# Gate products of output tiles moved between pooled projection, box and pool products, and each head's first score moved ahead of the half projection

**Trace summary.** One profiled execution on the slowest core, in us unless ns is written; L12 is line 12 of the kernel. 1 busy time (PEld: TensorE's weight loads), 2 busy tenths in 40 slices (PEclk: granted clock), 3 DMA queues, 4 the chain that ended last, 5 costly groups with the idle time before them and its releaser, 6 DMA issues.

```text
span 2028.0 us, 29108 instructions
## 1 busy us (share of the span) xinstructions
PE 1950.9 (96%) x9838; PEld 1643.0 (81%) x9838; DVE 1271.8 (63%) x2059; ACT 794.7 (39%) x1073; POOL 72.4 (4%) x142
## 2 busy tenths in 40 slices
PE   7999999989999999999999989999998999889998
PEld 2888888868887787788888868888886887889997
DVE  3666575657665475657576665756758678465556
ACT  2422322336554323442222344222234576446444
POOL 0000000000000000001000000000000000000000
PEclk8999999989999999999999989999998999999999
DMA  7345454423113243245445424544543333445554
GB/s 303 104 157 185 134 183 159 155 94 104 63 63 110 82 140 119 94 134 205 137 155 177 155 83 146 170 160 142 194 141 114 104 104 110 147 154 168 185 181 150
DMA packets 78661, 287.34 MB, mean 142 GB/s; under 512 B 8768, under 2 KB 10048, under 8 KB 77824
## 3 DMA queue, kind: packets, MB, share of 16 engines
q1 hardware_dynamic: 58912, 212.89, 31.3%
q0 software_dynamic: 19392, 73.34, 10.9%
q10 hardware_dynamic: 288, 0.18, 0.0%
HBM read 285.34 MB, written 1.05 MB: 141 GB/s over the span
## 4 chain that ended last, share of the span: by engine, by line
PE 92%; DVE 3%; DMA 2%; issue 1%; ACT 1%; DVEq 0%; SPq 0%; ACTq 0%
PE bank L327 26%; PE bank L329 26%; PE bank L328 26%; PE bank L441 2%; PE bank L603 1%; DMA raw<-weights 1%; PE bank L489 1%; PE bank L490 1%; PE bank L491 1%; PE bank L368 1%; PE bank L369 1%; PE bank L370 1%; PE bank L560 1%; PE bank L336 1%; PE bank L358 1%
## 5 line engine op out<-in xcount | busy, mean ns | idle before, releaser
L327 PE MATMUL bank<-u_hi,w_hi 128*128 128x512 f32 (+1 forms) x1856 | 676.0, 364 | 0.0
L329 PE MATMUL bank<-u_hi,w_lo 128*128 128x512 f32 (+1 forms) x1856 | 666.3, 359 | 0.0
L328 PE MATMUL bank<-u_lo,w_hi 128*128 128x512 f32 (+1 forms) x1856 | 666.3, 359 | 0.0
L875 DVE TENSOR_TENSOR w_lo<-raw,w_hi 128x1024 fp32r<-128x1024 f32 x384 | 468.9, 1221 | 217.6 <-ACT w_hi L626 189.0
L626 ACT ACTIVATE w_hi<-raw 128x1024 fp32r<-128x1024 f32 x384 | 405.0, 1055 | 491.8 <-DMA raw<-weights 482.2
L329 PEld LDWEIGHTS bank<-u_hi,w_lo 128*128 128x128 f32 x1856 | 350.4, 189 | 52.1
L328 PEld LDWEIGHTS bank<-u_lo,w_hi 128*128 128x128 f32 x1856 | 350.7, 189 | 51.6 <-issue 1.0
L327 PEld LDWEIGHTS bank<-u_hi,w_hi 128*128 128x128 f32 x1856 | 350.7, 189 | 51.5 <-issue 1.0
L327 PE MATMUL bank<-hid_hi,w_hi 128*128 128x512 f32 (+1 forms) x832 | 298.5, 359 | 0.7 <-DVE w_lo L875 0.5
L329 PE MATMUL bank<-hid_hi,w_lo 128*128 128x512 f32 (+1 forms) x832 | 298.2, 358 | 0.0
L328 PE MATMUL bank<-hid_lo,w_hi 128*128 128x512 f32 (+1 forms) x832 | 298.2, 358 | 0.0
(11 more groups left out here) (147 smaller groups left out, 1471.2 us busy)
## 6 DMA issues: line engine op xcount, KB each, us to landing
raw<-weights SPq DMA_DIRECT2D x384, 512.0 KB, 3.5
ada_raw<-adaw POOLq DMA_DIRECT2D x128, 512.0 KB, 4.5
start_w<-weights SPq DMA_DIRECT2D x8, 1024.0 KB, 12.3
box<-box POOLq DMA_DIRECT2D x4, 1024.0 KB, 7.6
h<-resid SPq DMA_DIRECT2D x1, 2048.0 KB, 19.4
silu_c<-c POOLq DMA_DIRECT2D x1, 1024.0 KB, 5.0
out<-sig_a SPq DMA_DIRECT2D x8, 128.0 KB, 2.0
poolw<-poolw POOLq DMA_DIRECT2D x2, 256.0 KB, 9.4
```

Source lines behind the costliest of these rows:

```text
L327: pe.matmul(ps, w_hi[:, slot, k, :], hi(k), start=first, stop=False)
L328: pe.matmul(ps, w_hi[:, slot, k, :], lo(k), start=False, stop=False)
L329: mm = pe.matmul(ps, w_lo[:, slot, k, :], hi(k), start=False, stop=last)
L875: dve.tensor_tensor(view(w_lo, (j % RING) * UNIT, [1, UNIT]), raw[:, j % RING, :], view(w_hi, (j % RING) * UNIT, [1, UNIT]).bitcast(F32), ...
```

**Starting point.**

- time, median of 3: 2028.95 us (2028.07 to 2029.58)
- span of the profiled execution: 2028.0 us
- TensorE (PE) busy: 1950.9 us, 96%
- VectorE (DVE) busy: 1271.8 us, 63%
- ScalarE (ACT) busy: 794.7 us, 39%
- PE's share of the chain that ended last: 92%
- gate tile, first matmul to that of the next product: layer 0: 709.02 to 714.47 us; layer 1: 1749.52 to 1752.40 us
- granted clock of TensorE, 708 to 733 us and 1728 to 1760 us: 1.00 and 0.89
- low part of one weight unit (L875), mean: 1221 ns

**Computes.**

```python
def mixer(u, w_in, ..., need_out):
    proj = u @ w_in
    q, zf, zb, i, g, pv, ga, gb = jnp.split(proj, IN_SPLITS, axis=-1)
    o, s_f, s_b = hgrn2_bidir(q, i, zf, zb, lb_f, lb_b, s0_f, s0_b)   # 4 heads
    ...
    a = (on.reshape(b, n, HG_HEADS * HG_DV) * jax.nn.silu(g)).astype(u.dtype)
    p = pool_mixer(pv, pool_w, pool_scale, on_grid)   # box mean - x, then 128x128 products
    merged = jax.nn.sigmoid(ga) * (a @ w_a) + jax.nn.sigmoid(gb) * (p @ w_b)
    return merged @ w_out, s_f, s_b
```

**Change tried.** The first two gate products go to the places before the box products and between the box products and the head's spread. The pool products take banks 0, 3, 7 and 6, and only the one in bank 6 waits for the last head. From there on the branches of tile t come ahead of the gate product of tile t+2, and the last two branch products follow each other. The weight units are put in that order. ScalarE and VectorE get the splits and sigmoids in the new order. For heads 1 to 3 the first score stands ahead of the first half projection and not behind it.

```diff
+GATE_BANK = (5, 4)
+POOL_BANK = (0, 3, 7, 6)
 # TensorE, heads
+                        if piece == 0 and head:
+                            scan_step(layer, head, 0)
...
-                            scan_step(layer, head, piece)
+                            if piece or not head:
+                                scan_step(layer, head, piece)
 # TensorE, behind the heads
+                def gate_b(ps, slot, unit_wait):
+                    half(ps[:, 0:nt], slot, 0, ND, hi(nt), lo(nt), unit_wait, done=True)
+
+                gate_b(bank[GATE_BANK[0]], 0, unit + 1)
                 pe.wait_ge(s_box, 48 * (layer + 1))
                 pe.wait_ge(s_pvo, 2 * (layer + 1))
...
+                gate_b(bank[GATE_BANK[1]], 1, unit + 2)
                 head_spread(layer, NH - 1)
-                pe.wait_ge(s_head, n0 + NH)
+                pe.wait_ge(s_dout, (layer + 1) * NG)
+                pe.wait_ge(s_x1, n0 + NH)
                 for g in range(NG):
-                    pe.wait_ge(s_dout, layer * NG + g + 1)
-                    pe.matmul(bank[4 + g][:, 0:nt], poolw[:, g, :], dpool[:, g, 0:nt],
+                    if POOL_BANK[g] == 6:
+                        pe.wait_ge(s_head, n0 + NH)
+                    pe.matmul(bank[POOL_BANK[g]][:, 0:nt], poolw[:, g, :], dpool[:, g, 0:nt],
                               start=True, stop=True).then_inc(s_pmm, 1)
-                with pe.Fori(0, ND // 2) as i:
+                with pe.Fori(0, ND // 2 - 1) as i:
                     for b in range(2):
-                        pe.wait_ge(s_mg, i * 2 + (layer * ND + b + 1))
-                        half(bank[4 * b][:, 0:nt], 2 * b, 0, ND, hi(nt), lo(nt), i * 4 + (unit + 2 * b + 1), done=True)
...
+                        branches(i, b, 2 + 2 * b)
+                        pe.wait_ge(s_sgb, i * 2 + (layer * ND + b + 1))
+                        gate_b(bank[4 * b], 3 - 2 * b, i * 4 + (unit + 2 * b + 4))
+                for b in range(2):
+                    branches(ND // 2 - 1, b, 2 + b)
 # ScalarE, behind the copies of the pooled projection
+                split_next(base, None, AHEAD)
+                gate_b(bank[GATE_BANK[0]], 0, base + 1)
+                split_next(base, None, 1 + AHEAD)
                 for g in range(NG):
                     act.wait_ge(s_dmm, layer * NG + g + 1)
                     act.activation(dpool[:, g, 0:nt], bank[g][:, 0:nt], ACT.Copy).then_inc(s_dout, 1)
+                gate_b(bank[GATE_BANK[1]], 1, base + 2)
                 head_hi(layer, NH - 1, nt)
...
+                def gate_and_merged(i, b):
+                    split_next(base, i, 2 * b + 2 + AHEAD)
+                    act.wait_ge(s_mg, i * 2 + (layer * ND + b + 3))
+                    gate_b(bank[4 * b], b, i * 4 + (base + 2 * b + 4))
+                    merged_hi(i * 2 + b)
+                    split_next(base, i, 2 * b + 3 + AHEAD)
+                with act.Fori(0, ND // 2 - 1) as i:
+                    gate_and_merged(i, 0)
+                    gate_and_merged(i, 1)
+                split_next(base + 2 * ND - 4, None, 2 + AHEAD)
+                merged_hi(ND - 2)
+                split_next(base + 2 * ND - 4, None, 3 + AHEAD)
                 merged_hi(ND - 1)
 # VectorE
                 head_diag(n0 + NH - 1, nt)
+                split_lo(base, None, AHEAD)
+                split_lo(base, None, 1 + AHEAD)
                 head_gate(n0 + NH - 1, nt)
...
-                def merge_branches(i, b, before):
-                    split_lo(base, i, 2 * b + AHEAD)
+                def merge_branches(i, b, before, at, gate=True):
+                    split_lo(base, i, at + AHEAD)
                     if before is not None:
                         merged_lo(before)
-                    dve.wait_ge(s_used, i * 4 + (base + 2 * b + 2))
+                    dve.wait_ge(s_used, i * 4 + (base + at + 1))
...
-                    split_lo(base, i, 2 * b + AHEAD + 1)
+                    if gate:
+                        split_lo(base, i, at + 1 + AHEAD)
                     if b == 0 and layer == 0:
                         ada_pair(i, ada_at)
...
+                merge_branches(0, 0, None, 2)
+                merge_branches(0, 1, 0, 4)
+                with dve.Fori(1, ND // 2 - 1) as i:
+                    merge_branches(i, 0, i * 2 - 1, 2)
+                    merge_branches(i, 1, i * 2, 4)
+                last_two = ND // 2 - 1
+                merge_branches(last_two, 0, ND - 3, 2, False)
+                merge_branches(last_two, 1, ND - 2, 3, False)
                 merged_lo(ND - 1)
```

More of the change, by code:

```diff
@@ L569, in mixer, with branches @@
                               start=True, stop=True).then_inc(s_pmm, 1)
-                with pe.Fori(0, ND // 2) as i:
-                    for b in range(2):
-                        pe.wait_ge(s_mg, i * 2 + (layer * ND + b + 1))
-                        half(bank[4 * b][:, 0:nt], 2 * b, 0, ND, hi(nt), lo(nt), i * 4 + (unit + 2 * b + 1), done=True)
[L576 to L582, removed]
+                def branches(i, b, at):
+                    pe.wait_ge(s_mg, i * 2 + (layer * ND + b + 1))
+                    half(bank[4 * b + 1][:, 0:nt], at % RING, 0, 4, lambda k: a_hi[:, k, 0:nt],
+                         lambda k: a_lo[:, k, 0:nt], i * 4 + (unit + at + 1))
+                    if b == 0:
+                        pe.wait_ge(s_plo, (layer + 1) * NG)
+                    half(bank[4 * b + 2][:, 0:nt], at % RING, 4, 8, lambda k: p_hi[:, k - 4, 0:nt],
+                         lambda k: p_lo[:, k - 4, 0:nt], None, done=True)
@@ L802, in mixer, with gate_b @@
                 ins.then_inc(s_pvo, 1)
+                def gate_b(ps, b, unit_used):
+                    act.wait_ge(s_used, unit_used)
+                    act.activation(sig_b[:, b, 0:nt], ps[:, 0:nt], ACT.Sigmoid).then_inc(s_sgb, 1)
+                split_next(base, None, AHEAD)
+                gate_b(bank[GATE_BANK[0]], 0, base + 1)
+                split_next(base, None, 1 + AHEAD)
                 for g in range(NG):
@@ L809, in mixer @@
                     act.wait_ge(s_pmm, layer * NG + g + 1)
-                    act.activation(p_hi[:, g, 0:nt], bank[4 + g][:, 0:nt], ACT.Copy, scale=psc(g)).then_inc(s_phi, 1)
+                    act.activation(p_hi[:, g, 0:nt], bank[POOL_BANK[g]][:, 0:nt], ACT.Copy, scale=psc(g)
+                                   ).then_inc(s_phi, 1)
                 def merged_hi(d):
@@ L1200, in mixer @@
                     dve.wait_ge(s_phi, layer * NG + g + 1)
-                    dve.scalar_tensor_tensor(out=p_lo[:, g, 0:nt], in0=bank[4 + g][:, 0:nt], scalar=psc(g),
+                    dve.scalar_tensor_tensor(out=p_lo[:, g, 0:nt], in0=bank[POOL_BANK[g]][:, 0:nt], scalar=psc(g),
                                              in1=p_hi[:, g, 0:nt].bitcast(F32), op0=ALU.mult, op1=ALU.subtract
@@ L1353, in mixer_units @@
         branch = np.stack([m.reshape(4, P, ND, P).transpose(2, 1, 0, 3) for m in (wa[l], wb[l])], 2)
-        units.append(np.stack([wgb, branch.reshape(ND, P, UNIT)], 1).reshape(2 * ND, P, UNIT))
+        branch = branch.reshape(ND, P, UNIT)
+        units.append(wgb[0:2])
+        units.append(np.stack([branch[:ND - 2], wgb[2:]], 1).reshape(2 * ND - 4, P, UNIT))
+        units.append(branch[ND - 2:])
         units.append(columns(w_out[l]))
```

**Outcome.** The kernel needs nearly the same time, 0.33% less.

The changed kernel takes 2021.78 us (median of 7, 2018.57 to 2026.48) where the kernel before takes 2028.97 us beside it (2028.07 to 2030.02). The ratio is 0.9967, with a 95% interval of 0.9957 to 0.9976: 7 us faster, give or take 2. The profiled execution has a time of 2021.78 us and a span of 2020.1 us.

A forecast was written before the change was run, and what follows sets the result against it. TensorE, busy 96% of the span and carrying 92% of the chain of waits, was taken as the bound. Savings of 14.7 us less 6.9 us coming back gave net 7.8 us: 2021.0 us, range 2016.5 to 2025.5.

The forecast's parts named there:

- The two waits of layer 0 go, 4.9 us.: Between last head and branches, layer 0: TensorE's waits for pooled projection and last head's low part vanish, saving 4.9 us.
- In layer 1 the first wait shrinks to 1.3 us and the second goes, 4.3 us.: Layer 1, after the last head: pooled-projection wait falls from 4.18 to 1.3 us, low-part wait is covered; saves 4.3 us.
- The clock, 2.2 us in layer 1.: Layer 1 box products: TensorE's clock no longer falls in the long wait; 6.53 us becomes 4.29, saving 2.2 us.
- The earlier scores, 3.3 us: Heads: six of eight first steps get their score a half earlier, cutting about 3.3 of 7.2 us waiting on mixed operands.
- 6.9 us come back at the end of the branches, as waits for the last merges.: Before the output product: splits and modulation products precede last merges; 3.9 us more waiting in layer 1, some 3 in layer 0.
- The other side, 2033 us: Splits block ScalarE ahead of pooled evictions, some 4 us per layer; end waits reach 10; about 2033 us. Chance of slower: 0.04.

**Why the prediction was right in its total, and where its terms missed.**

The forecast was 2021.0 us within 2016.5 to 2025.5, and the measured median is 2021.78 us. The main cause is the one that was forecast. The gate products fill waits that TensorE had between the last head and the branches, and keep its clock up there; a part of that is lost again because the last merges on VectorE stand behind weight splits, and in layer 0 behind four modulation products too. The number that shows the first: waits of 2.76 and 2.17 us (layer 0) and 4.18 and 1.42 us (layer 1) became 0, 0, 2.07 and 0, and the box products went from 8.58 to 7.07 and from 6.53 to 3.69 us. The number that shows the second: with the last merges put ahead of the splits and modulation products the kernel took 2015.09 us where the changed one took 2021.72 on the same chip. The gates do not make the 7 us by themselves, though. With the gate products moved and the scores left where they were, the kernel took 2026.52 us beside 2028.41 before: 1.9 us less by the medians and 3.0 by the ratio of 0.9985 (0.9977 to 0.9994), where the forecast's terms for the gates come to 4.9 + 4.3 + 2.2 - 6.9 = 4.5.

- *The two waits of layer 0 go, 4.9 us.* Right: 2.76 + 2.17, neither is left.
- *In layer 1 the first wait shrinks to 1.3 us and the second goes, 4.3 us.* The second went; the first was 2.07 us and, in a second trace, 2.72. It ends with a weight unit that VectorE must split ahead of the copy of the pooled projection. When TensorE came 5.7 us earlier (the last head's totals began at 1723.18 and not at 1728.88 us), the high part of that unit came only 4.84 us earlier (1725.27 and not 1730.11). The same holds with the score moves alone, where this wait was 5.05 us and not the 4.18 of before.
- *The clock, 2.2 us in layer 1.* The mechanism was right and the size was off. The step took half of the 8.58 us of the 32 box products of layer 0 for the full speed of the 16 of layer 1. But those 32 had themselves run partly at half clock, behind a wait of 2.76 us. At full clock they take 7.07 us and the 16 take 3.69. The gain was 2.84 us in layer 1 and another 1.51 in layer 0 that was not in the sum.
- *The earlier scores, 3.3 us* (the first score of three of the four heads ahead of a half projection; the forecast gives no working for the size). The heads of layer 0 became 2.3 us shorter and those of layer 1 0.6 us and, in a second trace, 1.5: together 2.9 and 3.7. But with the score moves alone the kernel took 2028.19 us beside 2028.41, a ratio of 0.9994 (0.9985 to 1.0003): the time saved was spent again at the pooled projection, where 1.4 us more of slow clock and 0.9 us more of waiting showed in the trace. With the gates moved, the same score moves were worth 4.8 us (2026.52 without them, 2021.72 with them, by the medians). As a term of its own in a sum this step failed: its worth depends on the wait behind the heads. But 2.7 us of the 4.8 stand at the start of the program in the traces (413.8 and 411.1 us, see below), and the gap between 6.9 us together and 1.2 + 3.0 alone, by the ratios, lies within the intervals; so it is not shown that the two parts help each other.
- *6.9 us come back at the end of the branches, as waits for the last merges.* Waits appeared where they were forecast and for the reason that was given, but smaller: 2.33 us and not 3 in layer 0, and 2.03 + 0.32 + 1.40 us less the 0.95 of before, 2.8 and not 3.9, in layer 1. What the forecast left out came on top: behind these waits the granted clock fell to 0.66 over 5 us in each layer, about 1.6 us each. Together that is 8.3 us.
- *The other side, 2033 us, if weight splits hold up ScalarE ahead of the pooled copies and the end waits grow to 10* (its own terms add up to 2032.3). It did not come: the second wait of both layers is gone, the first of layer 1 is 2.07 us, and the end waits are 6.0 us.
- *Not foreseen at all:* the second FFN of layer 0 became 1.6 us longer. Its wait for the sum of squares is 3.82 us and not 2.85. In the changed kernel VectorE's last split there waits 0.88 us for ScalarE's high part, whose weight unit took 4.67 us to land. All four traces of kernels with the gates moved have 3.8 to 4.3 us there, and both without have 2.85. Why that unit lands later was not tried and stays open.

So the gain at the pooled projection was larger than forecast (2.76 + 2.17 + 1.51 = 6.4 us in layer 0, 2.11 + 1.42 + 2.84 = 6.4 in layer 1, 12.8 together, where 4.9 + 4.3 + 2.2 = 11.4 were forecast), and the loss was larger too. The misses on the two sides were largely of one kind, the clock, and that they offset each other was luck. These rows leave 12.8 - 8.3 = 4.5 us; the stages from the pool to the output product became only 1.9 and 1.3 us shorter in the traces, so 1.3 us of the difference are not placed. That the total came within 0.8 us of the forecast is luck in part as well: those 3.2 us and 2.9 us in the heads, less 1.6 in the second FFN, are 4.5, and most of the rest of the difference between these two traces stands at the start of the program.

Two things limit these sums. First, 2.3 us of the difference between the first two traces stand ahead of any line that was changed: TensorE reached the mixer of layer 0 at 413.4 us before and 411.1 after. The six traces of this study have 410.9 to 411.2 in three cases, the changed kernel twice and the one with only the scores moved, and 413.4 to 413.8 in the other three; the 32 small matmuls of the start took 3.73 us in the three and 5.6 to 5.7 in the others, at another clock. Whether that goes by kernel or by execution is open; if it goes by kernel, some 2.3 of the 7 us are no work of the gates or the scores. Second, the times of one kernel spread by 6 to 9 us on the chip of the experiments, so a single trace carries a stage to about 2 us at best, as the heads of layer 1 show (178.3 us in the kernel with only the gates moved, 176.1 before, with the same TensorE work).

Behind the last wait of layer 1, 1.40 us, matmuls of 256 columns in the output product start 0.21 us apart, and later 0.12 us apart. The granted clock is 0.66 over the 5 us that hold the slow ones and 1.00 over the next 5. The Trainium skill, in "TensorE: Matmul & The Clock Gate", Part 1, "What's actually happening", has two states of this clock, 1.2 GHz and 2.4 GHz; the trace agrees, with its two spacings. The same section of the Trainium skill says that the number of slow matmuls at a kernel's start differs from run to run, with the phase of the hardware's activity monitor. Here, in the middle of a kernel, two waits of one length differed in the same manner: 2.35 us was followed by a clock of 0.66 in the changed kernel and by 1.00 in the one with only the gates moved. That the phase is the reason here too is not shown.

**What to carry to other kernels.**

When independent products are moved into a gap, look at what they stood between: here they gave VectorE the time to merge, and the last tiles without them paid for it. On an engine that takes its work in order, as VectorE does here, put the work that the next product needs ahead of the work that prepares a later one; that order, with ScalarE's last high part moved in the same way, was worth 6.6 us here by the medians and 5.5 by the ratios. A gain ahead of a wait can be lost in it: with the score moves alone the heads of layer 0 were 2.2 us shorter and the kernel 0.2 us. Take the full speed of a product from a stretch that no wait precedes, and price a wait on TensorE with the slow matmuls behind it, about 1.6 us for each fall at the output products here and 1.5 to 2.9 at the box products, and not by its length alone.

**What the runs showed of the hardware that was not expected.**

A wait of 2.3 us can be followed by half of TensorE's clock or by none of it: behind 2.33 and 2.35 us in the two traces of the changed kernel the clock fell (16 and 17 matmuls in the next 5 us), and behind 2.35 us in the kernel with only the gates moved it did not (23). Waits of 2.07, 2.44 and 2.72 us ahead of the box products of layer 1 left all 16 at 3.69 us, while 2.76 us in layer 0 was followed by box products 1.5 us longer in the kernel before and 2.9 us longer in the one with only the scores moved (8.58 and 9.95 us beside 7.07).
